# Both feed-forward up-projections of an eight-core decoder layer: seven half-depth products for eight, in two passes over pairs of token blocks

**Trace summary.** One profiled execution on the slowest core, in us unless ns is written; L12 is line 12 of the kernel. 1 busy time (PEld: TensorE's weight loads), 2 busy tenths in 40 slices (PEclk: granted clock), 3 DMA queues, 4 the chain that ended last, 5 costly groups with the idle time before them and its releaser, 6 DMA issues.

```text
span 1776.7 us, 24441 instructions; the slowest of 8 cores (1769.8 to 1776.7 us)
## 1 busy us (share of the span) xinstructions
PE 1688.3 (95%) x8200; PEld 795.3 (45%) x8200; DVE 916.9 (52%) x1491; ACT 673.6 (38%) x1080; POOL 272.0 (15%) x306
## 2 busy tenths in 40 slices
PE   5899999999998999999998899999999999999996
PEld 3444444554443444444444444443444444444443
DVE  3567554322368665565666443487853323333357
ACT  4431112122446676657676643344431111111134
POOL 1100001110001333233333344200010000000000
PEclk9999999999999999999999999999999999999999
DMA  7815527664456443423223548632260420420014
GB/s 168 183 22 80 113 72 128 99 92 80 108 126 140 67 88 56 92 45 61 47 45 46 135 96 190 182 85 36 42 101 0 72 36 1 71 36 13 6 48 143
DMA packets 84536, 144.52 MB, mean 81 GB/s; under 512 B 30528, under 2 KB 53056, under 8 KB 80704
## 3 DMA queue, kind: packets, MB, share of 16 engines
q0 software_dynamic: 25344, 62.40, 24.4%
q1 hardware_dynamic: 59072, 80.56, 16.5%
HBM read 165.74 MB, written 33.55 MB: 112 GB/s over the span
## 4 chain that ended last, share of the span: by engine, by line
PE 75%; DVE 11%; issue 6%; ACT 5%; DMA 2%; POOL 1%; DVEq 0%; ACTq 0%; SPq 0%; POOLq 0%
PE bank L770 72%; DVE hT L1435 2%; DVE T L1669 1%; DVE T L1668 1%; DVE T L1667 1%; DMA W<-f_w 1%; DVE SQN L1416 1%; DMA X<-x 1%; ACT SQN L1100 1%; DVE X L1578 1%; DVE X L1435 1%; POOL MU L1943 1%; ACT VS L1288 0%; ACT L1228 0%; ACT MU L1271 0%
## 5 line engine op out<-in xcount | busy, mean ns | idle before, releaser
L770 PE MATMUL bank<-hT,W 128*128 128x512 bf16 (+1 forms) x2912 | 634.8, 373 | 8.7 <-DVE hT L1435 3.2
L770 PEld LDWEIGHTS bank<-hT,W 128*128 128x128 bf16 x2912 | 285.3, 98 | 333.0 <-issue 12.6
L770 PE MATMUL bank<-HID,W 128*128 128x512 bf16 (+1 forms) x1448 | 328.5, 374 | 11.5 <-DVE X L1578 10.6
L1569 DVE TENSOR_TENSOR HID<-bank,STMP 128x512 bf16<-128x512 f32 (+1 forms) x182 | 122.1, 673 | 408.5 <-PE bank L770 361.4
L1149 ACT ACTIVATE STMP<-bank 128x512 f32<-128x512 f32 (+1 forms) x182 | 105.3, 581 | 538.0 <-PE bank L770 537.8
L1578 DVE SCALAR_TENSOR_TENSOR X<-bank,X 128x512 f32<-128x512 f32 (+1 forms) x264 | 175.5, 674 | 114.4 <-PE bank L770 111.7
L770 PEld LDWEIGHTS bank<-HID,W 128*128 128x128 bf16 x1448 | 141.1, 98 | 173.8 <-issue 16.7
L1100 ACT ACTIVATE SQN<-X 128x1024 bf16<-128x1024 f32 (+1 forms) x84 | 79.5, 971 | 143.0 <-DVE X L1578 53.8
L770 PE MATMUL bank<-hT,GW 128*128 128x512 bf16 x512 | 119.9, 379 | 10.7 <-DVE T L1669 6.2
L770 PE MATMUL bank<-hT,RW 128*128 128x512 bf16 x512 | 119.3, 379 | 5.0 <-DVE SG L1684 4.7
L770 PE MATMUL bank<-hT,LW 128*128 128x512 bf16 x512 | 116.4, 379 | 4.9 <-DVE hT L1435 2.8
(11 more groups left out here) (186 smaller groups left out, 1786.9 us busy)
## 6 DMA issues: line engine op xcount, KB each, us to landing
W<-f_w POOLq DMA_DIRECT2D x44, 512.0 KB, 7.4
W<-f_w POOLq DMA_DIRECT2D x44, 256.0 KB, 10.2
park<-X SPq DMA_DIRECT2D x4, 2048.0 KB, 11.7
gate_scr<-GU SPq DMA_DIRECT2D x64, 128.0 KB, 3.1
GIN<-gate_scr SPq DMA_DIRECT2D x8, 1024.0 KB, 8.4
X<-park SPq DMA_DIRECT2D x4, 2048.0 KB, 18.6
X<-x SPq DMA_DIRECT2D x7, 1024.0 KB, 12.7
out<-X SPq DMA_DIRECT2D x12, 512.0 KB, 3.7
```

The costliest lines, as they stand in the source:

```text
L770: ins = pe.e.matmul(out, w, m, start=start and i == 0, stop=stop and i == len(pairs) - 1, skip_group_check=True)
L1569: dve.e.tensor_tensor(hid(tb, gm, o, n), banks[b][:, 0:n], s, ALU.mult).then_inc(taken[b].sem, taken[b].on(m, tb))
```

**Timings so far.**

| | before |
|---|---|
| median of 3 runs | 1777.3 us (1776.35 to 1936.25) |
| the profiled execution's own time | 1778.3 us |
| its span on the slowest core | 1776.7 us |
| PE (TensorE matmul) busy | 1688.3 us (95%), 8200 matmuls |
| DVE (VectorE) busy | 916.9 us (52%) |
| ACT (ScalarE) busy | 673.6 us (38%) |
| chain that ended last | PE 75%, DVE 11%, issue 6%, ACT 5%, DMA 2% |
| read from HBM | 165.74 MB, 112 GB/s over the span |

**Reference program.**

```python
def swiglu(h, w1, w3, w2):
    return (jax.nn.silu(h @ w1) * (h @ w3)) @ w2
...
    # h: (2048, 1024) of one core; w1, w3: (1024, 2816); w2: (2816, 1024)
    x = x + 0.5 * swiglu(rmsnorm(x, ffn1_norm[l]), ffn1_w1[l], ffn1_w3[l], ffn1_w2[l])
    # token mixers (retention and a gated linear recurrence) and memory cross-attention
...
    x = x + 0.5 * swiglu(rmsnorm(x, ffn2_norm[l]), ffn2_w1[l], ffn2_w3[l], ffn2_w2[l])
return rmsnorm(x, final_norm)
```

**Change tried.**

```diff
-GROUPS = [6, 6, 5, 5]
-FIRST = [0, 6, 12, 17, 22]
+NP = 11
+PFIRST = ((0, 2, 5, 8, 11), (0, 3, 6, 9, 11))
+WPART = {"A11": 0, "A12": 512, "A21": 1024, "S3": 1024, "A22": 1536, "S1": 2048, "S2": 2560, "S4": 3072}
...
+def plain(which, q, j):
+    return q == 0 and j < (2 if which == 0 else 1)
...
+    def add_downs(q, g):
+        todo.extend([("down", q, g, tb, oc, 0, TB) for oc in range(KC) for tb in (2 * q, 2 * q + 1)])
+    def pair(q, j, n):
+        at = j - PFIRST[q][group_of(q, j)]
+        k = spread(n, 4 if at == 2 else 5) + [0]
+        k = [k[0], k[4], k[2], k[3], k[1]]
+        early = (which, q, j) != (0, 0, 2)
+        def it(kind, *what):
+            seq.append((kind, q, j) + what)
+        slot()
+        it("mul", 0, 1)
+        it("mul", 0, 2)
+        it("keep", 0, 1)
...
+        it("mul", 0, 5)
+        if not first:
+            it("mul", 1, 1)
+        it("add", 0, 11)
+        it("keep", 1, 1)
+        it("mul", 0, 6)
+        if not first:
+            it("mul", 1, 2)
+        it("keep", 0, 2)
+        slot()
+        it("silu", 11)
+        it("add", 1, 11)
+        if early:
+            weights(q, j, 1)
+        fill(k[4])
+        slot()
+        it("mul", 0, 7)
+        it("mul", 1, 5)
+        it("mul", 1, 6)
+        it("keep", 0, 3)
+        it("add", 0, 22)
+        it("keep", 1, 2)
+        fill(k[0])
+        slot()
+        if early:
+            weights(q, j, 2)
+        it("mul", 0, 4)
+        it("silu", 21)
+        fill(k[3])
+        slot()
+        it("silu", 22)
+        it("mul", 1, 7)
+        it("mul", 0, 3)
+        it("keep", 1, 3)
+        it("add", 1, 22)
+        if early:
+            weights(q, j, 3)
+        fill(k[2])
+        it("gate", 11)
+        slot()
+        it("add", 0, 12)
+        it("silu", 12)
+        it("mul", 1, 4)
+        it("gate", 22)
+        fill(k[1])
+        slot()
+        it("mul", 1, 3)
+        it("gate", 21)
+        it("add", 1, 12)
+        if early:
+            weights(q, j, 4)
+        it("gate", 12)
...
+        put(0, 1, 0, norm_items(f, 3, False))
+        put(0, 1, 6, norms(f, 3) + [[]] + prod_items(f, 3))
...
+            elif which == 1:
+                up(0, 0)
+                nprod(f, 2, 0, 4)
+                sums(0, 1)
+                up(0, 1)
+                nprod(f, 2, 4, 4)
+                sums(0, 2)
+                up(1, 1)
+                sums(0, 4, 3)
+                up(1, 0)
+                for k in range(1, 5):
+                    weights(0, 0, k)
...
-    UP, DOWN, NRM = (0, 1, 2, 3), (4, 5, 6), (7,)
+    UP, DOWN, TAIL, NRM = (0, 1, 2, 3), (6, 7), (2, 5, 6, 7), (6, 7)
+    BANK = {1: 0, 6: 0, 7: 0, 4: 0, 2: 1, 5: 2, 3: 2}
...
+        def product(which, q, j, r, k):
...
+            w = wpart(q, j, r, part)
+            name = ("W", which, q, j, r, k)
+            b, bank = open_tile(name, (3 * r + BANK[k],))
+            group(bank[:, :], [(w[:, i, :], act[:, i * TB:(i + 1) * TB]) for i in range(4)], start=k in (1, 2, 5)).then_inc(
+                made[b].sem, made[b].on(name))
...
+        def keep(which, q, j, r, s):
+            free_tile(which, q, j, {1: 11, 2: 12, 3: 22}[s])
+            b, k = tiles[("W", which, q, j, r, {1: 1, 2: 6, 3: 7}[s])]
+            act.wait_ge(made[b], k)
+            act.e.activation(ctile(r, s), banks[b][:, :], AF.Copy).then_inc(taken[b].sem, taken[b].on("W", which, q, j, r, s))
...
+        def weight_sum(which, q, j, k):
...
+            dve.e.tensor_tensor(wboth(q, j, to), wboth(q, j, x), wboth(q, j, y), op).then_inc(
+                wsum.sem, wsum.on(which, q, j, k))
+        def token_sum(which, q, k):
...
+            dve.e.tensor_tensor(tpart(q, k), x, y, ALU.subtract).then_inc(tsum.sem, tsum.on(which, q, k))
+        def add_part(which, q, j, r, tile):
+            b, k = tiles[("W", which, q, j, r, {11: 2, 22: 5, 12: 3}[tile])]
...
+            c = ctile(r, {11: 1, 12: 2, 22: 3}[tile])
+            dve.e.tensor_tensor(c, banks[b][:, :], c, ALU.add).then_inc(taken[b].sem, taken[b].on("add", which, q, j, r, tile))
+        def gate_hidden(which, q, j, tile):
...
+            if tile == 21:
...
+                dve.e.tensor_tensor(to, banks[b][:, :], ctile(0, 4), ALU.mult).then_inc(
+                    taken[b].sem, taken[b].on("gate", which, q, j))
+            else:
...
+                dve.e.tensor_tensor(to, ctile(0, s), ctile(1, s), ALU.mult).then_inc(gated_h.sem, gated_h.on(which, q, j, tile))
...
+        def load_pair(which, q, j):
+            if j >= 3:
+                t = tiles[last_mul(which, q, j - 3)]
+                pool.wait_ge(made[t[0]], t[1])
+            for par in range(2):
+                load13(which, q, j, par)
```

More of the change, by code:

```diff
@@ L99, in __getitem__, with blocks, pair_of, loaded @@
         return self.table[name] if self.final else self.table.get(name, (0, 1))
[L102 to L113, removed]
+def blocks(which):
+    return [(q, j) for q in range(2) for j in range(NP)]
+def pair_of(q, j):
+    return NP - 1 - j if q else j
+def loaded(q, j):
+    return (0, NP - 1 - j) if q and j < 3 else (q, j)
+def group_of(q, j):
+    return max(g for g in range(4) if PFIRST[q][g] <= j)
+def w2_loaded(q, g):
+    return (0, 3) if (q, g) == (1, 0) else (q, g)
+def done_in(q, j):
+    g = group_of(q, j)
+    if not (q or g):
+        return range(0)
+    k = spread(2 * KC, PFIRST[q][g + 1] - PFIRST[q][g])
+    at = j - PFIRST[q][g]
+    return range(sum(k[:at]) // 2, sum(k[:at + 1]) // 2)
+def plain(which, q, j):
+    return q == 0 and j < (2 if which == 0 else 1)
+def spread(n, places):
+    return [n * (i + 1) // places - n * i // places for i in range(places)]
 def ffn_order(which):
     seq = []
-    nth = [0]
+    f = "ffn1_norm" if which == 0 else "ffn2_norm"
+    after = "mix_norm" if which == 0 else "final_norm"
+    todo = []
+    extra = []
     def up(m, tb, o=0, n=TB):
         seq.append(("up", m, tb, o, n))
[L126 to L152, removed]
     def nsum(gain, tb, o=0, n=TB):
@@ L222, in ffn_order @@
[L222 to L249, removed]
@@ L277, in ffn_order, with nprod, fill, norm_items @@
-    return seq
-NORMS = ([("ffn1_norm", 0, 0), ("ffn1_norm", 0, 256), ("ffn1_norm", 1, 0), ("ffn1_norm", 1, 256), ("ffn1_norm", 2, 0),
-          ("ffn1_norm", 3, 0), ("mem_norm", 0, 0)] + [("mix_norm", tb, 0) for tb in range(4)]
+    def nprod(gain, tb, c, n, o=0, w=TB):
+        seq.append(("nprod", gain, tb, c, n, o, w))
+    def fill(n):
+        for _ in range(n):
+            if todo:
+                seq.append(todo.pop(0))
+    def norm_items(gain, tb, squares):
+        key = (gain, tb, 0, TB)
+        steps = [[("nadd",) + key + (1,)], [("nadd",) + key + (2,)], [("nadd",) + key + (3,), ("nadd",) + key + (4,)]]
+        if squares:
+            return [[("nsq",) + key + (0,)], [("nsq",) + key + (1,)], [("nsq",) + key + (2,)] + steps[0],
+                    [("nsq",) + key + (3,)] + steps[1], steps[2]]
+        return steps
@@ new lines, in ffn_order @@
+    put(0, NP - 1, 3, [[("T", 1, 1)], [("T", 1, 2)]])
+    put(1, 3, 0, norm_items(after, 0, False) + norm_items(after, 1, False) + norms(after, 0, 1) + [[]]
+        + prod_items(after, 1) + prod_items(after, 0))
+    if which == 0:
+        put(1, 6, 5, mproj[4:8])
+        put(1, 7, 2, [[("mfold", k)] for k in range(28)] + [[("mfold", 28), ("mfold", 29)], [("mfold", 30), ("mfold", 31)]])
+    def add_downs(q, g):
+        todo.extend([("down", q, g, tb, oc, 0, TB) for oc in range(KC) for tb in (2 * q, 2 * q + 1)])
@@ new lines, in weights, with sums @@
+    def weights(q, j, k):
+        q, j = divmod(NP * q + j + 1, NP)
+        if q < 2 and loaded(q, j) == (q, j):
+            seq.append(("S", q, j, k))
+    def sums(q, *ks):
+        seq.extend([("T", q, k) for k in ks])
+    for q, j in blocks(which):
+        g = group_of(q, j)
+        at = j - PFIRST[q][g]
+        if at == 0 and (q or g):
+            add_downs(*((q, g - 1) if g else (q - 1, 3)))
+        if plain(which, q, j):
+            a, b = 2 * j, 2 * j + 1
+            if which == 0 and j == 0:
+                seq.append(("const", 0))
+                nsum(f, 0, 0, 256)
+                nmm(f, 0, 0, 256)
+                nprod(f, 0, 0, 4, 0, 256)
+                nsum(f, 0, 256, 256)
+                seq.append(("const_a", 0))
+                nprod(f, 0, 4, 4, 0, 256)
+                nmm(f, 0, 256, 256)
+                for c in (0, 4):
+                    nprod(f, 0, c, 4, 256, 256)
+                up(0, 0, 0, 256)
+                up(1, 0, 0, 256)
+                up(0, 0, 256, 256)
+                up(1, 0, 256, 256)
+                nsum(f, 1, 0, 256)
+                up(2, 0)
+                nmm(f, 1, 0, 256)
+                for c in (0, 4):
+                    nprod(f, 1, c, 4, 0, 256)
+                up(3, 0)
+                nsum(f, 1, 256, 256)
+                up(0, 1, 0, 256)
+                nmm(f, 1, 256, 256)
+                for c in (0, 4):
+                    nprod(f, 1, c, 4, 256, 256)
```

(164 more changed lines are left out.)

783 lines of the change are left out of this document (388 added, 395 removed).

**Forecast.** TensorE was taken to set the time, with the added work fitting on other engines. From 1777 us, 71 us of matmuls go and 25 us of waits (9, 8, 4 and 4) come back: 1731 us, range 1708 to 1768.

**Effect.** Run time went down by 0.61%.

The changed kernel takes 1768.39 us (median of 9 runs), the kernel before in the same session 1778.73 us. The ratio is 0.9939, with a 95% interval of 0.9921 to 0.9957: 0.6% faster, 10 to 11 us where 46 were forecast, and 0.4 us above the top of the range. Ratios and their intervals leave out the slow runs, in which the cores of a die had a lower granted clock.

A forecast was written before the change was run, and what follows sets the result against it.

The forecast's parts named there:

- The direction: Whole kernel: faster by over 2% at chance 0.61, within 2% at 0.30, slower by over 2% at 0.09.
- the products' own worth: Both feed-forward layers, 41 of 44 pair blocks: 328 matmuls go, all on the path, at 0.2155 us each, 71 us saved.
- 9 us on waits in that layer's first two tile pairs: Second layer's start: VectorE needs about 16.4 and 18.2 us against 13.8 and 12.1 of matmuls, adding 9 us.
- The tail that is no longer halved: Kernel's end, where TensorE was already only 32 of 47 us busy: adds 4 us.
- VectorE's load: Per pair block: adds, weight sums, gates and down results take 13.3 us against 19.0 us of matmuls, so they fit.
- the first layer's side work: First layer's rotary and norm work: adds 8 us.
- ScalarE's time per tile pair: Per pair block: 10 evictions of 0.6 us, 6 us against 19.0 us of matmuls, so they fit.
- transfers should not bind: Second layer's middle: weight reads rise about 1.7 times, DMA share from 0.22 to some 0.4, without limiting the time.
- The strongest case against the forecast: Shared-bank copies run late in ScalarE's or VectorE's fixed order; TensorE waits 2 us or more in 41 blocks: about 1790 us.
- the hand-offs by themselves: Passing PSUM banks from one product to the next: adds 4 us.

**Why the gain was a quarter of the forecast.**

- **The direction and the products' own worth were right.** 328 matmuls of 0.2155 us are 71 us. In the second layer, where 168 of them went, the stage fell from 465.1 to 436.4 us: 28.7 us of 36.2 were kept. The forecast put 9 us on waits in that layer's first two tile pairs, where VectorE sums and scales without down-projections in between. The whole layer lost 7.5 us, but the listed waits of TensorE in its first 46 us are 2.7 us, so that this term fits the measured loss is in good part luck. The tail that is no longer halved cost 5.2 us where 4 were forecast. VectorE's load was foreseen too (70% forecast, 65% measured in the second layer's middle), and TensorE kept its pace beside it.
- **The term that failed is the first layer's side work, forecast at 8 us; about 40 us went missing there.** 160 matmuls fewer should have ended the layer 34.5 us earlier; it ended 5.7 us later (537.8 against 532.1 us). The forecast added up ScalarE's time per tile pair, 6 us of 19, found that it fits, put its 8 us on rotary and norm work, and gave the centring of the value weights no price. That centring had moved from VectorE to ScalarE: 27.5 us of small operations between 81 and 186 us, in the same in-order queue as the copies that hand a PSUM bank from one product to the next. TensorE waited for those copies 18.9 us on the slowest core and 9.9 us on the fastest. With the centring and its transfers left out it waited 1.8 us on one core, the first layer ended 16.7 us earlier, and the kernel took 1756.2 in place of 1768.4 us. This is the largest single cause.
- **Part of that goes through the DMA queues.** The forecast said that transfers should not bind, from a DMA share of 0.22 in the second layer. In the first 240 us of the first layer the share was 0.54 before and 0.82 after (slowest cores). It was right for the weights all the same: they came 1.7 times in that layer, and no wait for them longer than before shows in the trace. It was wrong for what shares the queues. A 512 KB store of centred weights, issued at a DMA share of 0.98, landed after 27.9 us on the slowest core. ScalarE's next operation waited 7.8 us for it, because the new layout lets that operation write over the stored buffer, and from one weight load of TensorE to the next it took 10.3 us; on the other cores it was 3.3 to 11.3 us.
- **How much is ScalarE's time and how much the transfers' is not settled.** With half the bytes of weights behind the first three tile pairs, and all compute the same, TensorE's gap at the store was 2.4 us and the layer ended 9.2 us earlier. With the transfers kept but 42 of the 64 centring operations gone it ended 8.0 us earlier, and that gap shrank too, to 3.1 to 5.8 us. The two gains overlap, and each compares medians over 4 or 8 cores that lie some 8 us apart, 18 us in the changed kernel. DMA traffic is not all of the loss: with fewer bytes three quarters of it stayed. But in the first 240 us only 5.8 of 37.4 MB were gone, so a larger share of it is not excluded.
- **The rotary angles are the second part.** With them and the centring left out, and the constant tables made later, the layer ended 25.4 us earlier (1746.8 us in all). With the angles alone left out it ended 5.6 us earlier, and the total did not change (1769.6 us). Making the constant tables later without leaving anything out ended the layer 6.6 us later (1771.2 us in all): a wait of 6.4 us became one of 2.9 us and one of 6.65 to 8.35 us further on. So the three do not add up one by one.
- **Waits were dear twice, because of the clock.** In the first layer the slowest core of the kernel before had 3.4 us of granted half clock (1.2 GHz in place of 2.4), the slowest after 37.5 us, each stretch begun in a wait of TensorE or within 1 us of its end. From the distances between weight loads (those of 0.24 to 0.45 us, less 0.216 us each) slow matmuls cost 13.0 us there, 2.2 us before; the longer distances, the waits themselves, cost 71 us against 35. Together that is 47 us more, which covers the 44 us that went missing between these two cores. The section "Terms" of the page "TensorE: Matmul & The Clock Gate" in the Trainium skill puts the penalty at about the slow time x (1 - K/N), K of N being the share of clock pulses let through, here a half; by it 37.5 us would cost some 19 us, an estimate. The 13.0 us read here are less; part of the slow time fell into waits, as into that of 10.3 us. The forecast had no term for this.
- **In order means in order.** The same page, under "Architectural detail", calls the queues of ScalarE and VectorE strict first-in first-out. The trace agrees: at 115.6 us the copy started within 0.1 us of the end of the centring operations ahead of it, with TensorE idle since 112 us.
- **The strongest case against the forecast named the right mechanism with the wrong trigger.** It said that copies would run late in ScalarE's fixed order and cost 2 us in each of the 41 tile-pair blocks, 1790 us. They do run late, but hardly in the second layer: all TensorE waits for copies there are 2.0 us on the slowest core. So the hand-offs by themselves, forecast at 4 us, are cheap; what stands between them is not.
- **What stays open.** Some 15 of the 40 us are not shown by a run, and the gain is 4 us smaller on the slowest core than in the sum of the stages' medians. The trace has candidates: the wait of 6.4 us before the first product with a sum, at 62 us, and several of 1.4 to 2.8 us at the norms of the later token blocks (234, 258, 283 and 353 us). The middle stage is 3.7 us longer, and I did not test why. Not tried either: the centring on VectorE, where it was before, and the centring on ScalarE with a buffer of its own, which would take away the wait for the store alone.

**What to carry to other kernels.**

When products hand a PSUM bank over through a copy, the copying engine's queue becomes part of the critical path: price every operation and every transfer wait that stands between two copies by its longest stay, not by the engine's busy share. Slack that an average shows (6 of 19 us here) is worth nothing to a matmul that waits for the next item of the queue, and moving side work along the same queue moves the wait. Before traffic is raised, look at which small transfers some in-order engine waits for, and whether it waits only because a buffer was laid over another: here those got late while the weights did not. And read the DMA share in the stage that will carry the load, not in the quietest one.

**What the runs showed of the hardware that I had not expected.**

- Transfers of one kind differed widely: on the slowest core the four 512 KB stores of centred weights, issued at 96, 130, 162 and 186 us, landed after 9.8, 5.8, 5.6 and 27.9 us. ScalarE's wait for the last of them was 7.6 us or more on the four cores whose first layer ended last (539 to 545 us) and 3.4 us or less on the others (528 to 537 us). The cores' spans lay 22 us apart (7 before), and 10 us once centring and rotary angles were gone.
- A ScalarE operation with a sum output comes as two records, 0.40 us for 128x256 and 0.18 us for reading the accumulator, but the records overlap: such operations followed each other every 0.40 us at 112 to 115 us. On VectorE before, the sums of a whole 128x2048 tile took 2.28 us; eight times 0.40 on ScalarE are about 3.2 us.
- VectorE's sums in fp16 ran at the price of the bf16 sums of the kernel before: 0.68 us for 128x1024 against 0.69 us.
